# Weight casts and two small loads at the head of a hybrid decoder layer: a new order

## The diff under test

GpSimd issues the cast of the first unit's X weights at once, behind one small memset, and no longer after row 0 of x. The casts of XC, GL, GC and CC wait for rows 3, 5, 6 and 7 of x (before: X, XC, GL, GC and CC for rows 0, 2, 5, 6 and 7). The loads of the two matrices of the head-wise norms (`ones`, `blk`, 32 KB each) are issued by SyncE's queue, behind the wait for the GC weights, and no longer by ScalarE. On TensorE the transposes of row 4 come before the first XC product and no longer behind it.

```diff
@@ sp_program
             load_x(h, g)
         h.wait_ge(d_wk[0][KINDS.index("GC")], 16)
+        h.dma_start(out=ones[:], in_=ones_d).then_inc(d_nrm, 16)
+        h.dma_start(out=blk[:], in_=blk_d).then_inc(d_nrm, 16)
         load_x(h, 8)
         load_x(h, 9)
@@ pool_program
         h.memset(one_row, 1.0).then_inc(p_one, 1)
+        cast_kind(h, 0, 0)
         h.memset(mhalf[:], -0.5).then_inc(p_ini, 1)
...
         halo_x(h, 0)
         halo_a(h, 0)
-        for k, g in enumerate((0, 2, 5, 6, 7)):
+        for k, g in ((1, 3), (2, 5), (3, 6), (4, 7)):
             h.wait_ge(d_x0[g], 16)
             cast_kind(h, 0, k)
@@ pe_program
             if u == 0:
+                transposes(h, 4)
                 proj(h, u, 1)
-                transposes(h, 4)
                 transposes(h, 5)
                 transposes(h, 6)
                 proj_first(h, 4)
@@ act_program
-        h.dma_start(out=ones[:], in_=ones_d).then_inc(d_nrm, 16)
-        h.dma_start(out=blk[:], in_=blk_d).then_inc(d_nrm, 16)
         copy_xT(h, 4)
         copy_xT(h, 5)
```

## The computation

```python
xn   = rms_norm(x, ln_g)
b, c, x_conv, g_conv, x_lru, g_lru = split(xn @ w_in, 6, axis=-1)      # 1024 columns each
y_conv = b * causal_conv3(c * x_conv)
y_conv = headwise_rms_norm(y_conv, 8, conv_out_g) * silu(g_conv)
u    = causal_conv4(x_lru) + lru_conv_b
r, i = sigmoid(block_diag(u, w_a) + b_a), sigmoid(block_diag(u, w_i) + b_i)
a    = exp(8 * r * log_sigmoid(lam))
h[t] = a[t] * h[t-1] + sqrt(1 - a[t]**2) * (i[t] * u[t])
y_lru = headwise_rms_norm(h, 16, lru_out_g) * silu(g_lru)
out  = rms_norm(x + concat(y_conv, y_lru) @ w_out, final_g)
```

## Where the time went without the edit

| | us |
|---|---|
| median of 3 runs | 975.45 (974.35 to 976.32) |
| the profiled execution: its time | 975.56 |
| its span on the slowest core (all cores: 971.5 to 974.5) | 974.5 |
| TensorE busy (matmul) | 953.3 (98%) |
| VectorE busy | 757.3 (78%) |
| ScalarE busy | 761.0 (78%) |
| GpSimd busy | 149.5 (15%) |

### Profiler output for the unedited kernel

How to read it: one execution, slowest core, us unless ns; L and a number is a source line. 1 busy time by engine, 2 the same in 40 slices (tenths; PEclk the granted TensorE clock), 3 DMA queues, 4 the chain that set the end, 5 groups by cost and what they waited for, 6 DMA issues and landing times.

```text
span 974.5 us, 16049 instructions; the slowest of 8 cores (971.5 to 974.5 us)
## 1 busy us (share of the span) xinstructions
PE 953.3 (98%) x4468; PEld 436.0 (45%) x4468; DVE 757.3 (78%) x772; ACT 761.0 (78%) x1053; POOL 149.5 (15%) x279
## 2 busy tenths in 40 slices
PE   5899999999999999999999999999999999999997
PEld 3444444444444444444444444444444444444443
DVE  4599999997887787787788787778777777777644
ACT  6699999998887877887878877877877878877522
POOL 2222222221111111111111111111100000100000
PEclk9999999999999999999999999999999999999999
DMA  8987777786445566445566445555334454230342
GB/s 213 152 143 150 135 130 135 134 148 142 102 105 116 107 135 135 106 103 112 109 140 132 104 102 118 109 119 106 71 74 87 108 109 92 70 79 23 129 154 106
DMA packets 47462, 113.14 MB, mean 116 GB/s; under 512 B 28177, under 2 KB 28305, under 8 KB 43538
## 3 DMA queue, kind: packets, MB, share of 16 engines
q0 software_dynamic: 7344, 54.79, 34.1%
q1 hardware_dynamic: 39314, 56.90, 19.8%
q10 hardware_dynamic: 720, 0.43, 0.2%
HBM read 143.83 MB, written 16.78 MB: 165 GB/s over the span
## 4 chain that ended last, share of the span: by engine, by line
PE 94%; DMA 2%; ACT 1%; issue 1%; DVE 1%; SPq 0%; POOL 0%; ACTq 0%; DVEq 0%; POOLq 0%
PE ps L417 66%; PE ps L494 22%; PE ps L452 3%; DMA Y<-x 2%; PE ps L463 1%; PE ps L458 1%; DVE cB L891 0%; SPq L229 0%; ACT junk L604 0%; DVE cB L897 0%; PE ps L430 0%; POOL sti L312 0%; DVE cA L877 0%; ACT cY L694 0%; ACT l L688 0%
## 5 line engine op out<-in xcount | busy, mean ns | idle before, releaser
L417 PE MATMUL ps<-xnT,wbuf 128*128 128x512 bf16 x3056 | 677.7, 379 | 0.9 <-ACT l L635 0.5
L417 PEld LDWEIGHTS ps<-xnT,wbuf 128*128 128x128 bf16 x3056 | 298.9, 98 | 361.6 <-issue 3.1
L494 PE MATMUL ps<-wout,Y 128*128 128x512 bf16 x1024 | 229.0, 379 | 0.0
L494 PEld LDWEIGHTS ps<-wout,Y 128*128 128x128 bf16 x1024 | 100.1, 98 | 120.9 <-issue 0.6
L862 DVE SCALAR_TENSOR_TENSOR l<-l,PAR,l 128x1024 f32<-128x1024 f32 x96 | 123.0, 1281 | 11.5 <-ACT l L635 5.0
L988 DVE TENSOR_TENSOR xr<-ps,xr 128x512 f32<-128x512 f32 x56 | 38.5, 690 | 88.5 <-PE ps L494 88.5
L716 ACT ACTIVATE l<-ps,epsb 128x512 f32<-128x512 f32 x64 | 42.1, 697 | 72.1 <-PE ps L463 72.1
L317 POOL TENSOR_TENSOR sto<-sto,mhalf 128x1 f32<-128x1 f32 x31 | 32.5, 1049 | 360.9 <-DVE sto L960 360.9
L891 DVE SCALAR_TENSOR_TENSOR cB<-cA,PAR,cB 128x1024 f32<-128x1024 f32 x64 | 82.1, 1282 | 6.7 <-POOL cA L339 3.0
L942 DVE TENSOR_TENSOR_SCAN l<-l,HS 128x1024 f32<-128x1024 f32 x32 | 75.2, 2351 | 7.2 <-DVE l L934 7.2
L928 DVE SCALAR_TENSOR_TENSOR l<-l,l 128x1024 f32<-128x1024 f32 x32 | 39.1, 1223 | 39.3 <-ACT l L670 39.3
(11 more groups left out here) (86 smaller groups left out, 1029.4 us busy)
## 6 DMA issues: line engine op xcount, KB each, us to landing
wbuf<-w_in_r POOLq DMA_DIRECT2D x30, 1536.0 KB, 14.5
xin<-x SPq DMA_DIRECT2D x28, 512.0 KB, 4.4
xr<-x SPq DMA_DIRECT2D x28, 512.0 KB, 14.2
out<-xr SPq DMA_DIRECT2D x27, 512.0 KB, 2.7
Y<-x SPq DMA_DIRECT2D x8, 512.0 KB, 10.4
wout<-w_out_r POOLq DMA_DIRECT2D x8, 512.0 KB, 15.5
wbuf<-w_in_r POOLq DMA_DIRECT2D x12, 256.0 KB, 12.6
out<-xin SPq DMA_DIRECT2D x4, 512.0 KB, 2.7
```

The source lines that it names most:

```text
L417: last = h.matmul(b, lhsT=wbuf[s][:, kk, k, :], rhs=xnT[m % 2][:, k, half(i)], start=(k == 0), stop=(k == NK - 1))
L494: last = h.matmul(bank[b], lhsT=y_block(m, t, c), rhs=wout[:, c, half(i)], start=(c == 0), stop=(c == 15))
```

## On the chip

About level: a run takes 0.2% less time than it did.

The time fell from 975.41 us to 973.47 us (medians of 16 runs each): ratio 0.998, with a 95% interval of 0.9972 to 0.9988, so 1.9 us (1.2 to 2.7).

A forecast was written before the change was run, and what follows sets the result against it. TensorE bounds the kernel past 33 us, so only the head can gain: 0.9 us (loads) plus some 0.2, less about 0.1, takes 975.45 to 974.4 us. Range 972.7 to 976.0 us in 8 of 10 cases.

The forecast's parts named there:

- The two loads on ScalarE: Head, ScalarE before the copies of rows 4 and 5: loads of the norms' matrices, 0.88 us on the path; about 0.9 us gained.
- The earlier X weights: Head, TensorE at 16.48 us: its 2.72 us wait ends, but it stands again 1.30 us at 27.44 us for ScalarE's copies.
- the landing of row 6: Head, transfers of x: X cast some 5 us earlier, XC cast waiting for row 3; estimated gain 0 to 1 us.
- rows 0 to 4 have slack before row 5: Head, rows of x: row 0 may come later, but rows 0 to 4 have slack before row 5; no size given.
- at no cost that I can see: Head, SyncE's queue: SyncE issues the two loads afterwards without visible cost, leaving about 0.9 us gained.
- The way to the other side: Head, TensorE: XC weights landing at 26 us or later start rows 5 to 7 some 3 us late; about 977.5 us.

## Looking back

### Why the prediction was right, and where its sum was not

**The outcome.** The time was forecast to fall by 1.0 us to 974.4 us, with a range of 972.7 to 976.0; it fell by 1.9 us to 973.5 us. The direction, the place (the head, before 33 us) and the range were right; half of the gain was missed.

**The main cause.** In the head TensorE can begin the products of rows 4 and 5 of x only when two chains have both ended: its own (landing of the X weights, products of rows 0 to 3, first product with the XC weights, transposes of rows 4 to 6) and ScalarE's (statistics of eight rows, two loads, copies of rows 4 and 5). Before the change the first ended last on six cores and the second on two. The change shortens both at their ends. On TensorE's side row 4 is now transposed ahead of the first XC product, in time that earlier X weights made free, and the 1.09 us for which TensorE stood before the transposes of row 6 is gone. The first XC product itself starts where it did (22.5 us, mean of the cores, before and after); from it to the products of row 4 passed 4.1 to 4.5 us on six cores before and 2.6 to 2.8 on six after. On ScalarE's side the two loads no longer stand ahead of the copies.

The parts don't add up, which is what two chains that end together would give: with the loads moved alone the ratio was 0.9993 (0.9984 to 1.0002), with the X cast moved alone 1.0001, with the loads put back 1.0002, with TensorE's old order put back 0.9998, and with all of it 0.998. So, with the new casts in place, the loads and the order are both needed. For the casts the evidence is weaker: added to the moved loads with TensorE's old order they made the median core about 0.5 us faster and the slowest no faster. Loads and order with the old casts were not tried together, so how much of the gain needs the earlier X weights stays open.

**Step by step.**
- The two loads on ScalarE "lie on the path", "about 0.9 us gained". They stood on it on the profiled core and one other. Issuing both took 1.1 to 1.7 us on the eight cores; the 0.88 us is what of it stood on the slowest core's chain. Moved alone they gave 0.7 us, not clear of nothing. Put back into the whole change they took the whole gain away, as TensorE then waited for ScalarE's copies on seven of eight cores, for 0.6 to 3.0 us.
- TensorE's new order, with the transposes of row 4 ahead of the first XC product. This is the step that failed: the sum has no term for it. The scaled rows have two buffers, so VectorE may scale row 6 only when row 4 is transposed, and behind the XC product that came so late that TensorE stood for 1.09 us before row 6, on all eight cores. With the old order put back alone the stall returned (1.09 us on seven cores, 0.69 on one), and the kernel took about 1.8 us more on the slowest core and 0.7 us more on the median core.
- The earlier X weights end a wait of 2.72 us, "but that is not worth 2.72 us: TensorE stands again before rows 4 and 5". The conclusion held, the reason did not: it was read from the slowest core, and on six of the other seven TensorE did not stand there. What took the time back stands earlier: the first XC product started no sooner, since TensorE now waited there for the XC weights.
- For the landing of row 6, "0 to 1 us", "more likely the lower half". This term was mis-sized. The cast issued behind row 6 started at 21.3 us before and 19.3 us after (means of the eight cores), so row 6 landed about 2 us earlier. Little of that reached the copies: row 1 came later (its statistics start at 11.2 us for 9.7), and ScalarE, with some 1.77 us a row, ended row 7's only 0.5 us earlier.
- "rows 0 to 4 have slack before row 5", should row 0 come later. They did, but it was used up: after the change ScalarE works from row 1 to row 7 nearly without a gap.
- SyncE issues the two loads "at no cost that I can see". Not quite: they stand ahead of rows 8 and 9 of x in its queue and took 1.0 to 1.9 us there. After the change ScalarE waited 2.4 to 2.9 us for row 8 on three cores, and these three took 0.5 to 1.1 us longer than the others from the head to the end. How much of that wait is the loads' is not shown: row 8 was issued no later than before (27.2 us before, 26.6 after, means of the cores), while ScalarE came to it sooner.
- The way to the other side, XC weights that land at 26 us or later and hold rows 5 to 7: the wait came on seven of eight cores, but with 0.2 to 1.5 us, as the weights let the product start at 21.8 to 23.5 us.

That the range held is in part luck: its largest term, the loads, shows as 0.9 us or more of the kernel's time only with both other parts in place, and for one of these the sum has no term.

**The clock.** The time is that of the slowest of eight cores, and that was in both profiles the one whose granted clock fell after waits in the head: core 5 at 0.57 for some 4 us before (the first product with the GL weights took 2.74 us for 1.89), core 4 at 0.50 to 0.84 after (the first XC product took 3.48 us for 1.89). With the loads put back it fell on four cores behind the wait for the copies; eight unused products in that wait kept 1.00 on all cores. A wait does not always do it: without these products 2.23 us of waiting brought core 5 to 0.50, and 2.19 us left core 7 at 1.00. The clock is not what the change gained: on the seven cores that kept theirs, the median start of the first long run of products moved from 31.2 to 29.3 us. The Trainium skill, TensorE: Matmul & The Clock Gate, "What's actually happening", says that the throttled state is the default and activity releases it; the traces agree, with 0.50 granted behind a wait of 2.98 us and 1.00 where the wait was filled.

### What to carry to other kernels

Before a wait is called worthless because the engine waits again behind it, look at the same stretch on every core: the slowest core's chain of waits may be another than that of the other seven, and the time is the slowest's. Give every part of a change a term in the sum, the order of instructions on an engine too. Where two chains of nearly equal length meet, take single parts out of the whole change as well as trying them alone, as each alone may show nothing. And keep the issuing of loads off an engine whose next instruction another engine waits for.

### What the runs showed of the hardware that was not expected

The issue of one and the same 32 KB load on ScalarE's queue took 0.49 to 2.73 us, over all traces in which it stood there; its mean over the cores was 0.9 us before, 1.2 with the whole change but the loads put back, 1.5 with the unused products added to that, and 1.6 with the X cast moved alone, in one execution each. What it waited for, no trace here shows. The Trainium skill, DMA: Bandwidth & Descriptors, "Issuing engines are not separate DMA queues", calls the time that a sequencer needs to start a DMA usually small beside the DMA; here the profiled load before the change took 0.70 us to issue and landed 14.4 us later, so that agrees, but the small part was the one that others waited for.
